# A reordered instruction list on every engine, and transposes by DMA from the fourth tile on, in a hybrid Hawk/HGRN2 block

### Which function is being tuned?

```python
h = rms_norm(x, norm_g); z = h @ w_in              # 1024 -> 8 x 1024 columns
xa, ga, q, f_pre, i_in, gb, gm = split(z)
xa = causal_depthwise_conv(xa)                     # width 4
ya = rg_lru(xa) * silu(ga)                         # gates: 8 blocks of 128x128; linear scan over time
f = lb + (1 - lb) * sigmoid(f_pre); k = 1 - f
o = hgrn2_chunked(silu(q), k, i_in, log(f))        # 8 heads, chunks of 64, carried state 128x128
yb = rms_norm(o, hg_norm_g) * silu(gb)
g_a, g_b = sigmoid(gm + b_merge)
x = x + (g_a * (ya @ proj_a) + g_b * (yb @ proj_b)) @ w_out
return rms_norm(x, final_norm_g)
```

### What does the change do?

Units 24 to 39 join `TURNED`. In the first tile the merge gates are given out 4, 4, 4, 2, 1, 1 over stages 0 to 5, the projection xa moves to the end of stages 0 to 3 and is emptied by VectorE (units up to 9), the second half of the values moves from stage 1 to stage 2, and the small matmuls of stages 1 to 5 come 8 or 16 dense matmuls earlier. VectorE's list has a form of its own for stages 0 to 3; the normalisation of the next tile's input moves from the end of phase 2 to the start of phase 3, and in stages with fewer than two gates evictions come earlier. ScalarE's squares of the output rows, with the roots, gains and stores behind them, move to the start of phases 3 and 0. Four of the last tile's gates are copied out of PSUM by VectorE ahead of ScalarE's tanh.

```diff
-TURNED = range(40, 62)
+TURNED = range(24, 62)
@@ def gates(c):
-    if t == 0:
-        return [("gma" if ph < 2 else "gmb", 0, 4 * (ph % 2) + e) for e in range(4)]
+    if 0 <= c < 6:
+        lo, hi = ((0, 4), (4, 8), (8, 12), (12, 14), (14, 15), (15, 16))[c]
+        return [("gma" if e < 8 else "gmb", 0, e % 8) for e in range(lo, hi)]
@@ TensorE, def flow(c):
-            for u in units(c + 1):
-                yield from xa(u)
+            if c == -1 or c > 3:
+                for u in units(c + 1):
+                    yield from xa(u)
...
-            if ph == 1 and t < NTILES:
+            if c == 2 or c > 4 and ph == 1 and t < NTILES:
                 for j in range(4):
                     yield from val(t, 1, j)
...
+            if 0 <= c < 4:
+                for u in units(c + 1):
+                    yield from xa(u)
@@ TensorE, the loop over stages
-            early = 0 if gated(c) else 32 if c <= 4 * NTILES else 80
+            early = {1: 16, 2: 16, 3: 16, 4: 8, 5: 8}.get(c, 0) if gated(c) else 32 if c <= 4 * NTILES else 80
@@ ScalarE, the loop over stages
             for u in prev[:1]:
                 k_turn(u)
+            if 0 < t < NTILES and ph == 3:
+                y_square(t - 1, 0)
+            if t > 1 and ph == 0:
+                y_square(t - 2, 2)
...
+            if t > 1 and ph == 0:
+                y_square(t - 2, 3)
...
             for u in cur[:1]:
                 lru(u)
-            if 0 < t < NTILES and ph == 3:
-                y_square(t - 1, 2)
             for u in cur[1:]:
                 lru(u)
-            if 0 < t < NTILES and ph == 3:
-                y_square(t - 1, 3)
...
-            for u in prev:
+            for u in prev[:1]:
                 o_turn(u)
             for u in cur[1:]:
                 decay_exp(u)
-            if 0 < t < NTILES and ph == 2:
-                y_square(t - 1, 0)
+            for u in prev[1:]:
+                o_turn(u)
@@ VectorE, new functions
+        def xa(u):
+            gate.wait_ge(s.pe_xa, u + 1)
+            gate.wait_ge(s.d_conv, 4 * (u - 1))
+            gate.wait_ge(s.p_hsave, n_carry(u - 2))
+            dve.tensor_copy(XA[u % 2][:, 3:3 + TT], bank["xa", u // 8, u % 8][:, :]).then_inc(s.d_xraw)
...
+        def graw(m):
+            gate.wait_ge(s.pe_gmb, 8 * (NTILES - 1) + m + 1)
+            gate.wait_ge(s.d_scan if m < 2 else s.d_conv, NU - 2 if m < 2 else 4 * NU)
+            dve.tensor_copy(GRAW[m], bank["gmb", NTILES - 1, m][:, :]).then_inc(s.d_graw)
@@ VectorE, the loop over stages
+                if ph == 3 and t < NTILES - 1:
+                    for k in range(4):
+                        ht(t + 1, k)
+                for u in old:
+                    yb(u)
+                if ph == 3 and t < NTILES - 1:
+                    for k in range(4, 8):
+                        ht(t + 1, k)
...
+            if t > 0 and len(gates(c)) < 2:
+                next(e, None)
             for u in prev[:1]:
                 state(u)
...
-            if ph == 2 and t < NTILES - 1:
-                for k in range(8):
-                    ht(t + 1, k)
```

More of the change, by code:

```diff
@@ L55 @@
 d_eps d_dp d_onf d_nh d_cst d_sq0 d_ad0 d_xraw d_conv d_xcb d_gx d_xm d_scan d_ya d_bs d_br d_sub d_g3 d_q d_k d_att d_st d_red d_on d_yb
-d_vv d_pa d_pb d_mix d_wo d_y d_ylm d_yl d_dg d_ht
+d_vv d_graw d_pa d_pb d_mix d_wo d_y d_ylm d_yl d_dg d_ht
 p_set p_halo p_hsave p_hst p_b0 p_rs p_rx p_ry p_yl""".split()
@@ L66, in gates @@
     t, ph = divmod(c, 4)
-    if t == 0:
-        return [("gma" if ph < 2 else "gmb", 0, 4 * (ph % 2) + e) for e in range(4)]
+    if 0 <= c < 6:
+        lo, hi = ((0, 4), (4, 8), (8, 12), (12, 14), (14, 15), (15, 16))[c]
+        return [("gma" if e < 8 else "gmb", 0, e % 8) for e in range(lo, hi)]
     if t == NTILES:
         return [("gmb", NTILES - 1, e) for e in range(8)] if ph == 0 else []
-    if t < 0 or t == 1 and ph < 2:
+    if t < 0:
         return []
@@ L201, in _build @@
     XL = [HT[0][:, 4 * g:4 * g + 4, :].rearrange("p c t -> p (c t)").bitcast(F32) for g in range(2)]
+    GRAW = [XC[0][:, :], XC[1][:, :], XA[0][:, 0:TT], XA[1][:, 0:TT]]
     class Gate:
@@ L308, in xa @@
             else:
-                yield from head("xa", u, s.pe_xa, (s.a_xa, u - 1))
+                yield from head("xa", u, s.pe_xa, (s.d_xraw, u + 1) if u < 10 else (s.a_xa, u - 9))
         def gm(kind, t, m):
             done, free = (s.pe_gma, s.a_gma) if kind == "gma" else (s.pe_gmb, s.a_gmb)
-            yield from group_fm(kind, t, m, done, (free, 8 * t + m + 1), HT[t % 2], (s.d_ht, 8 * t))
+            raw = kind == "gmb" and t == NTILES - 1 and m < 4
+            yield from group_fm(kind, t, m, done, (s.d_graw, m + 1) if raw else (free, 8 * t + m + 1), HT[t % 2], (s.d_ht, 8 * t))
         def pa(t, m):
@@ L586, in _ @@
             for pos in range(0, 26):
-                if t < NTILES - 1 and (ph, pos) in ((0, 2), (0, 14), (1, 2), (1, 10)):
-                    stat_load(t + 1, ((0, 2), (0, 14), (1, 2), (1, 10)).index((ph, pos)))
+                if t < NTILES - 1 and (ph, pos) in ((0, 2), (0, 16), (1, 2), (1, 10)):
+                    stat_load(t + 1, ((0, 2), (0, 16), (1, 2), (1, 10)).index((ph, pos)))
                 if 0 < t < NTILES:
@@ L597, in _ @@
                         row_load(t - 1, 3)
-                if t > 1 and ph == 0 and pos in (2, 5):
-                    y_store(t - 2, 2 + (pos - 2) // 3)
+                if t > 1 and ph == 0 and pos in (13, 15):
+                    y_store(t - 2, 2 + (pos - 13) // 2)
                 weights(c, pos, pos + 1)
@@ L653, in halo_save @@
             if t % NT < NT - 1:
-                if u < 2:
+                if u < 10:
                     gate.wait_ge(s.d_xraw, u + 1)
                 else:
-                    gate.wait_ge(s.a_xa, u - 1)
+                    gate.wait_ge(s.a_xa, u - 9)
                 gate.wait_ge(s.p_halo, u + 1)
@@ L737, in _ @@
                 y_root(t - 1, 0)
+            if t > 1 and ph == 0:
+                y_root(t - 2, 2)
             weights(c, 2, 4)
@@ L740, in _ @@
                 y_root(t - 1, 1)
+            if t > 1 and ph == 0:
+                y_root(t - 2, 3)
             if nxt:
@@ L770, in _ @@
             weights(c, 20, 22)
-            if 0 < t < NTILES and ph == 3:
-                y_root(t - 1, 2)
-                y_root(t - 1, 3)
             weights(c, 22, 99)
@@ L818, in gm @@
             else:
-                gate.wait_ge(s.pe_gmb, 8 * t + m + 1)
+                src = bank[kind, t, m][:, :]
+                if t == NTILES - 1 and m < 4:
+                    gate.wait_ge(s.d_graw, m + 1)
+                    src = GRAW[m]
+                else:
+                    gate.wait_ge(s.pe_gmb, 8 * t + m + 1)
                 gate.wait_ge(s.pe_wo, 8 * t)
-                act.activation(GB[:, m, :], bank[kind, t, m][:, :], AF.Tanh, bias=dp(64 + m), scale=0.5).then_inc(s.a_gmb)
+                act.activation(GB[:, m, :], src, AF.Tanh, bias=dp(64 + m), scale=0.5).then_inc(s.a_gmb)
         def xa(u):
@@ L969, in _ @@
             if not cur:
-                for row in rows[:6]:
+                for row in rows[:2]:
                     gm(*row)
-                head, tail = rows[6:7], rows[7:]
+                head, tail = rows[2:4], rows[4:]
             for u in cur[:1]:
@@ L1000, in _ @@
                 scaled(prev[0], 0, 1)
-            if not rows:
+            if len(rows) == 1 and cur:
                 for u in nxt:
@@ L1023, in _ @@
                 scaled(u, 1, 4)
-            if rows and (ph != 2 or t == 0):
+            if len(rows) > 1 and ph != 2 and c > 3:
                 for u in nxt[:1]:
@@ L1362, in _ @@
                 y(t - 1, 0)
[L1363 to L1372, removed]
+            if c == 3:
+                for u in old:
+                    yb(u)
+                for u in prev:
+                    att(u)
+                for u in prev:
+                    ya(u)
+                for k in range(8):
+                    ht(1, k)
+            else:
+                for u in prev[:1]:
+                    ya(u)
+                for u in prev[1:]:
+                    ya(u)
+                if ph == 3 and t < NTILES - 1:
+                    for k in range(4):
+                        ht(t + 1, k)
+                for u in old:
+                    yb(u)
+                if ph == 3 and t < NTILES - 1:
+                    for k in range(4, 8):
+                        ht(t + 1, k)
+                for u in prev:
+                    att(u)
             if 0 < t < NTILES and ph == 3:
@@ L1375, in _ @@
             if t > 1 and ph == 0:
+                y(t - 2, 2)
                 y(t - 2, 3)
@@ L1385, in _ @@
                 state(u)
-            if ph == 2:
+            if ph == 2 or t > 0 and len(gates(c)) < 2:
                 next(e, None)
@@ L1389, in _ @@
                 red(u)
-            if ph == 2:
-                next(e, None)
+            if c < 4:
                 for u in cur[1:]:
```

(107 more changed lines are left out.)

### What does the profiler show before the change?

How to read it: one execution, slowest core, us unless ns; L and a number is a source line. 1 busy time by engine, 2 the same in 40 slices (tenths; PEclk the granted TensorE clock), 3 DMA queues, 4 the chain that set the end, 5 groups by cost and what they waited for, 6 DMA issues and landing times.

```text
span 1489.5 us, 28337 instructions; the slowest of 8 cores (1470.3 to 1489.5 us)
## 1 busy us (share of the span) xinstructions
PE 1374.5 (92%) x7154; PEld 649.4 (44%) x7154; DVE 1077.7 (72%) x1927; ACT 932.5 (63%) x1651; POOL 387.9 (26%) x761
## 2 busy tenths in 40 slices
PE   6897988999998999999998999999999999999986
PEld 2343434444444444444443444444444444444432
DVE  5577756797676977678776787779776787787565
ACT  3676655666675667667666667656766656666641
POOL 4243324543342333322222213112111112001101
PEclk9999989999999999999999999999999999999998
DMA  9998879999899979997699856883668544765431
GB/s 180 198 165 135 124 129 171 159 144 170 167 195 197 161 186 181 219 220 173 171 218 234 211 159 184 232 215 111 181 210 228 157 129 120 213 177 166 141 124 57
DMA packets 144763, 257.37 MB, mean 173 GB/s; under 512 B 37472, under 2 KB 37600, under 8 KB 143712
## 3 DMA queue, kind: packets, MB, share of 16 engines
q0 software_dynamic: 46368, 89.94, 40.4%
q1 hardware_dynamic: 74304, 159.86, 35.0%
q10 hardware_dynamic: 23936, 5.77, 2.3%
HBM read 301.91 MB, written 37.75 MB: 228 GB/s over the span
## 4 chain that ended last, share of the span: by engine, by line
PE 49%; DVE 14%; issue 12%; DMA 12%; ACT 9%; POOL 1%; ACTq 1%; SPq 1%; DVEq 1%; POOLq 0%
PE PS L292 43%; DMA wbf<-WS 6%; DMA XR<-x 2%; DMA WS<-wpk 2%; DVE BB L1127 2%; DVE XC L1088 1%; DVE XR L1248 1%; PE PS L351 1%; DVE VV L1217 1%; ACT L858 1%; ACT XA L828 1%; PE PS L391 1%; ACT L789 1%; DVEq L212 1%; DVE GB L1229 1%
## 5 line engine op out<-in xcount | busy, mean ns | idle before, releaser
L292 PE MATMUL PS<-HT,WS 128*128 128x512 bf16 x3584 | 851.6, 386 | 73.1 <-ACT QT L789 35.2
L292 PEld LDWEIGHTS PS<-HT,WS 128*128 128x128 bf16 x3584 | 344.3, 99 | 484.2 <-issue 130.1
L639 POOL DMA_DIRECT2D WS<-wpk x291 | 159.3, 552 | 382.8 <-PE PS L292 179.8
L1088 DVE SCALAR_TENSOR_TENSOR XC<-XA,PAR,XC 128x512 f32<-128x512 f32 x192 | 143.7, 749 | 11.9
L292 PE MATMUL PS<-SGB,WS 128*128 128x512 bf16 x512 | 126.7, 393 | 11.4 <-DVE VV L1217 11.1
L677 POOL TENSOR_SCALAR SMALL<-SMALL 128x4 f32<-128x4 f32 x64 | 13.0, 203 | 467.8 <-DVE SMALL L1191 467.3
L292 PE MATMUL PS<-SG,WS 128*128 128x512 bf16 x512 | 119.7, 387 | 6.4 <-DVE GA L1223 6.4
L333 PE MATMUL PS<-WS,HT 128*128 128x512 bf16 x512 | 117.6, 379 | 0.3 <-DVE XR L1248 0.2
L351 PE MATMUL PS<-WR,GB 128*128 128x512 bf16 x512 | 115.1, 379 | 0.1
L1163 DVE TENSOR_TENSOR ATT<-PS,MSK 128x512 bf16<-128x512 f32 x64 | 44.3, 692 | 90.8 <-PE PS L391 90.8
L1127 DVE TENSOR_TENSOR_SCAN BB<-KEEP,BB 128x512 f32<-128x512 bf16 x64 | 78.0, 1219 | 13.3 <-ACT BB L858 11.8
(11 more groups left out here) (136 smaller groups left out, 2163.9 us busy)
## 6 DMA issues: line engine op xcount, KB each, us to landing
WS<-wbf SPq DMA_DIRECT2D x335, 256.0 KB, 4.3
WS<-wpk POOLq DMA_DIRECT2D x305, 256.0 KB, 11.5
XR<-x SPq DMA_DIRECT2D x58, 512.0 KB, 7.3
wbf<-WS SPq DMA_DIRECT2D x80, 256.0 KB, 7.4
y<-XR SPq DMA_DIRECT2D x30, 512.0 KB, 3.1
HT<-xt POOLq DMA_DIRECT2D x7, 1024.0 KB, 17.3
WR<-wpk POOLq DMA_DIRECT2D x8, 256.0 KB, 11.8
GA<-xt SPq DMA_DIRECT2D x2, 512.0 KB, 6.7
```

Source lines behind the costliest of these rows:

```text
L292: g = pe.matmul(ps, W[:, k * 128:(k + 1) * 128], src[:, k, :], start=(k == 0), stop=(k == 7))
L639: pool.dma_start(out=WS[slot][:, :], in_=dram["wpk"][k]).then_inc(ws_cast[slot], 16)
L1088: dve.scalar_tensor_tensor(C[:, :], X[:, k:k + TT], par(P_CW + 8 * k + m), C[:, :], ALU.mult, ALU.add).then_inc(s.d_conv)
```

### How long did it take before?

| what | value |
|---|---|
| time, median of 3 (lowest to highest) | 1490.92 us (1488.94 to 1491.75) |
| profiled execution, its time and its span | 1491.41 us, 1489.5 us |
| TensorE / VectorE / ScalarE / GpSimd busy | 92% / 72% / 63% / 26% |
| granted TensorE clock, 135 to 180, 180 to 225, 225 to 270 us | 0.92, 0.85, 0.92 |
| DMA share, 0 to 45, 45 to 90, 90 to 135, 135 to 180 us | 0.98, 1.05, 1.01, 0.79 |
| DMA share, 360 to 540, 540 to 720, 900 to 1080 us | 0.95, 0.90, 0.70 |
| ScalarE busy, 540 to 720 us | 122.55 of 180 us |
| TensorE's wait for the q eviction, 600 to 945 us, and after 945 us | 2.9 us, 14.2 us |
| TensorE's wait for an eviction into GB by ScalarE (L821), after 945 us | 6.0 us, once |

### Did it help?

Run time went down by 0.66%.

| | before | after |
|---|---|---|
| time, median of 20 runs each | 1492.22 us | 1482.6 us |
| ratio, undisturbed runs | 1 | 0.9934 (95% interval 0.9909 to 0.996) |
| span of the profiled execution | 1489.5 us | 1477.0 us |
| mean granted TensorE clock, median core of each die | 0.977, 0.979 | 0.979, 0.983 |

The change makes the kernel faster by 0.66%, about 10 us. That is the forecast's direction and less than half of its 21 us; the time lies inside its range. Some runs of both kernels were disturbed on one die, which lifts the medians a little; the ratio leaves them out.

The account below looks back on a forecast made before the run. TensorE, busy 92% of the span, was taken to set the time. Terms 18 + 5 + 7 - 8 + 3 + 4 = 29 us of gain, less 8 us for first-tile weights, gave 1470 us, range 1448 to 1490.

Parts of the forecast that it names:

- 3 for the output squares: ScalarE's block at the end of stages: 3 us gained because the squares of the output leave it.
- 4 for the last gates: Last tile: its last gates go through VectorE, against a 6.0 us wait there; 4 us gained.
- 18 of waits: TensorE before 360 us: 18 of 30 us of waits for q, pa and value evictions were to go.
- 5 of clock: TensorE's lowered clock, 0.85 at 180 to 225 us: 5 us more to be gained.
- 7 off TensorE: Turning K and normed output by DMA takes 16 units x 2 groups of four transposes off TensorE: 7 us.
- 8 of new waits: Newly turned units: 8 us charged for new waits, as ScalarE trades 16 evictions for 32 issues, 28 us more.
- the way to the other side: Turns at DMA share 0.90 land late, stalling VectorE 2 us in each of 8 stages, weights 14 us; near 1494 us; slower 0.13.
- the 8 us taken off for weights: First tile, DMA share already near 1.0: a faster TensorE meets its weights there, so 8 us off the gain.

### Why was the prediction right in direction and wrong in size?

The forecast was 21 us faster; measured are 10 us. The 10 us are three large parts that nearly cancel, and each was mis-sized: a gain of about 44 us where the forecast had 7, a cost of about 15 us where it had a gain of 23, and a cost of about 21 us where it had 1. That the time still lies in the stated range is luck.

**The main cause of the gain** is the part of the reordering that acts behind the first tile: the output squares, the earlier evictions, the moved normalisation and the copies of the last gates. Done alone, with the first tile's stages and the turned units as before, it took the kernel from 1487.5 to 1442.3 us (ratio 0.9704). The forecast had 7 us for it: 3 for the output squares and 4 for the last gates. Moving the squares alone, with their roots, gains and stores, gave 1469.2 us, 18 us. The forecast did read one mechanism: the squares of the output rows stood in the block of ScalarE that the next stage's q eviction waits for, and TensorE's wait for that eviction fell from 20.0 to 12.1 us after 320 us. What failed is the size. The squares were priced at 3 us, by the q wait of the last tiles alone, though they stand in every tile from the second on, and TensorE's 15.2 us wait for the value evictions after 320 us, which went to 2.0 us with them, was left out. Stages 4 and 5, where evictions come earlier and no square stands yet, gave another 10 us, by the starts of the stages; the forecast had no term for that. The remaining 16 us (44 - 18 - 10) lie in the moved normalisation, the last gates and the other places; they were not separated.

**The first tile's part (stages 0 to 5) was forecast at 23 us of gain (18 of waits, 5 of clock) and costs about 15 us.** With it the reordering took 1457.0 us, without it 1442.3 (by the ratios to the kernel before, 0.979 and 0.9704, it is 13 us). This is the step with the wrong sign. The forecast argued that small matmuls which come earlier let the block of logarithms and exponentials that ends a stage on ScalarE start sooner, so that the next q eviction, which sits behind it, comes sooner. The q wait before 360 us did fall, from 16.6 to 11.3 us, but not by that: with the matmuls at their old counts (8 earlier in stage 3 alone) it is as short, 10.1 us before 320 us. And TensorE's list is walked in order too: the small matmuls reached their place before their operands were ready, and dense matmuls that could have run stood behind them. Before 320 us TensorE waits 12.4 us for such operands; at the old counts it waits 0.7 us and the reordering takes 1447.8 us. So 6 (by the ratios) to 9 us of the 15 are shown to be this, and by the starts of the stages they fall in stages 4 and 5, where the small matmuls came 8 dense matmuls earlier. The rest of the cost, 5 to 7 us, is open. Of the 5 us for the clock little came: on the slowest core the granted clock rose from 0.85 to 0.96 at 180 to 225 us, but fell from 0.97 to 0.92 at 45 to 90 us and from 1.00 to 0.96 at 270 to 315 us.

**The earlier turns (blocks of units 24 to 39 transposed by DMA) were forecast to cost 1 us net (7 off TensorE against 8 of new waits) and cost about 21.** Without them the changed kernel took 1457.0 us (ratio 0.979 against 0.9934); put alone into the kernel before they gave 1507.4 against 1487.5 us. The forecast charged the turns for ScalarE's issue time and named a crowded DMA as the way to the other side, priced at 30 us at the worst, but it put the likely cost at what the turned tiles 5 to 7 show, where the DMA share is 0.56 to 0.70. (By its own terms that other side, in place of the 8 us taken off for weights, comes to 1491 - 29 + 30 = 1492 us, not 1494.) In tiles 3 and 4 of the changed kernel the share is near 1 (1.07 at 590 to 750 us, 0.91 at 750 to 910), with casts, weight stores and a 1 MB input per tile. Around stage 14 the turns land after 20 us and more, and an issue holds ScalarE's whole list for 9 to 18 us in stage 14 and 6 to 11 in stage 18. That was in no term: the forecast charged an issue at its usual 1.2 us and let a late landing stall VectorE and the weights only. From stage 12 to 20 TensorE waits 26.9 us with the early turns and 4.8 without (means of the cores); 9.6 are for an eviction behind the held issue, and those for weights grew by 2, not by 14. With most casts and weight stores taken out of tiles 3 and 4, the same turns left that stretch at 336.8 us instead of 363.4, below the 340.3 us of the kernel that turns nothing there and keeps the casts. The lighter casts alone can have brought little of that, since TensorE waits only 4.8 us in that stretch when nothing is turned. That shows the cause: where the turns fall, not the turns.

The Trainium skill says in "DMA: Bandwidth & Descriptors", Issuing engines are not separate DMA queues, that DMAs of all issuing engines interleave on the same 16 DMA engines and that the time an engine spends to issue one is usually small against the DMA. The first half agrees with the trace: K's turns, issued by ScalarE, land after 11.6 us in the median at 580 to 900 us beside GpSimd's casts and after 7.0 us with most of these gone. The second holds for the median issue of 1.2 us and not for the one of 14.5 us.

**The 8 us taken off for weights in the first tile** answered to nothing: none of the waits listed for TensorE before 360 us is for a weight load. The right direction came from the later part, which the forecast had made the smallest.

### What carries over to other kernels?

Before work is moved from the busiest engine to DMA, read the DMA share of the very stretch it moves to, and whose in-order list the issue sits in: with most casts and weight stores out of the way the turns of units 24 to 39 cost nothing that shows, and beside them the same turns cost 21 us. Moving small dependent work earlier in the list of the engine that sets the time pays only when its operands are there by then; otherwise it holds back the independent work behind it. A change of many parts is sized part by part, with each wait given to one part: here 44 us gained and 15 and 21 lost came out as about 10.

### What did the runs show of the hardware that was not expected?

The issue of a DMA is not a fixed cost of its engine: it was 1.2 us in most cases and 14.5 us when ScalarE had three turns under way behind a crowded DMA, and the engine's next instruction waited with it. All 16 issues of over 5 us in the changed kernel, two on each core, began with three earlier turns not yet landed and ended only after the first of these had landed, by 0.4 to 6.1 us. With four units fewer turned there were never more than two under way, and the longest issue took 3.9 us. Three under way are not enough by themselves: in the kernel before such issues took 1.2 us, and there the first of the three landed within 2.2 us of the issue's start.

Turned bytes take more of the DMA engines than plain ones. The queue table of the page has the turns on q10 (packets, MB, share of the 16 engines); the first two lines are after, the last is before:

```profile
q1 hardware_dynamic: 74304, 159.86, 36.6%
q10 hardware_dynamic: 41344, 9.97, 5.8%
```

```profile
q10 hardware_dynamic: 23936, 5.77, 2.3%
```

The 22 x 2 turns of before (K and the normed output of 22 units) took 0.023 x 1489.5 = 34 us for 5.77 MB, 5.9 us a MB; the 32 added ones, if the others took their 34 us still, took 0.058 x 1477.0 - 34 = 52 us for 4.20 MB, 12 us a MB; q1's copies took 0.366 x 1477.0 / 159.86 = 3.4 us a MB. The times of packets cannot be work alone (at 590 to 750 us of the changed kernel they add up to 1.07 of the 16 engines' time), so 12 is not the turn's own work, but even the turns of the emptier tiles are 1.7 times the plain copies. At 580 to 900 us alone the turns took 13 us a MB in the changed kernel (0.140 x 320 us for 3.41 MB) and 7 with most casts gone (0.081 x 320 us for 3.54 MB). The Trainium skill states in "Advanced Engine Details and Errata", X-Bar Transpose (TRN2), that transposing DMAs are as fast as regular ones; these rows differ, and for this kernel the measurement decides.
